# Transposing x for the state update with VectorE and DMAs inside SBUF instead of TensorE

**Profile.** One profiled execution on the slowest core, in us unless ns is written; L12 is line 12 of the kernel. 1 busy time (PEld: TensorE's weight loads), 2 busy tenths in 40 slices (PEclk: granted clock), 3 DMA queues, 4 the chain that ended last, 5 costly groups with the idle time before them and its releaser, 6 DMA issues.

```text
span 866.1 us, 13720 instructions; the slowest of 8 cores (862.3 to 866.1 us)
## 1 busy us (share of the span) xinstructions
PE 842.0 (97%) x5122; PEld 721.0 (83%) x5122; DVE 622.9 (72%) x1118; ACT 508.9 (59%) x754; POOL 295.0 (34%) x350
## 2 busy tenths in 40 slices
PE   5999999999999999999999999999999999999996
PEld 4778878888887888887887889888898989999884
DVE  4868998656977756987759748847964847756565
ACT  6586665775655776656655565646365535455464
POOL 2737881000320000220136418824960896000001
PEclk9999999999999999999999999999999999999999
DMA  8776557777555787554573763682465345675652
GB/s 271 225 235 182 159 164 227 222 250 208 156 147 161 199 284 186 159 161 137 143 203 110 220 179 100 174 286 88 129 220 177 120 147 170 180 250 191 192 172 73
DMA packets 50898, 157.19 MB, mean 181 GB/s; under 512 B 4848, under 2 KB 13456, under 8 KB 50832
## 3 DMA queue, kind: packets, MB, share of 16 engines
q1 hardware_dynamic: 48480, 148.94, 57.5%
q10 hardware_dynamic: 2352, 7.37, 2.7%
HBM read 144.72 MB, written 11.57 MB: 180 GB/s over the span
## 4 chain that ended last, share of the span: by engine, by line
PE 82%; DVE 8%; ACT 4%; issue 2%; DMA 2%; SPq 0%; ACTq 0%; DVEq 0%
PE bank L1423 25%; PE bank L1425 24%; PE bank L1424 24%; PE bank L1588 3%; DVE conv_out L1182 2%; DMA w_again<-in_units 1%; DMA xin<-in_x 1%; DVE m L1252 1%; PE bank L1622 1%; PE bank L1651 1%; PE bank L1535 1%; PE bank L1640 1%; ACT conv_out L889 1%; ACT L895 1%; ACT cbuf L888 1%
## 5 line engine op out<-in xcount | busy, mean ns | idle before, releaser
L1423 PE MATMUL bank<-h_hi,w_hi 128*128 128x512 f32 (+2 forms) x920 | 336.1, 365 | 2.2 <-ACT zps L960 1.8
L1425 PE MATMUL bank<-h_hi,w_lo 128*128 128x512 f32 (+2 forms) x920 | 329.5, 358 | 0.0
L1424 PE MATMUL bank<-h_lo,w_hi 128*128 128x512 f32 (+2 forms) x920 | 328.7, 357 | 0.0
L753 POOL TENSOR_TENSOR w_lo<-w_raw,w_hi 128x256 fp32r<-128x256 f32 x288 | 247.4, 892 | 205.0 <-ACT w_hi L799 204.9
L1423 PEld LDWEIGHTS bank<-h_hi,w_hi 128*128 128x128 f32 x920 | 174.3, 190 | 28.3 <-ACT zps L960 2.0
L1425 PEld LDWEIGHTS bank<-h_hi,w_lo 128*128 128x128 f32 x920 | 174.2, 189 | 25.7
L1424 PEld LDWEIGHTS bank<-h_lo,w_hi 128*128 128x128 f32 x920 | 174.6, 190 | 22.6
L1182 DVE SCALAR_TENSOR_TENSOR conv_out<-cbuf,par,conv_out 128x512 f32<-128x512 f32 x160 | 128.5, 803 | 69.6 <-ACT conv_out L889 64.2
L799 ACT ACTIVATE w_hi<-w_raw 128x1024 fp32r<-128x1024 f32 x114 | 119.8, 1056 | 63.6 <-DMA w_raw<-in_units 59.4
L762 POOL TENSOR_TENSOR h_lo<-xch,h_hi 128x256 fp32r<-128x256 f32 x48 | 42.2, 899 | 236.4 <-ACT h_hi L834 236.4
L895 ACT ACTIVATE conv_out<-conv_out,par 128x512 f32<-128x512 f32 x80 | 57.7, 722 | 91.1 <-DVE conv_out L1186 90.8
(11 more groups left out here) (236 smaller groups left out, 1247.1 us busy)
## 6 DMA issues: line engine op xcount, KB each, us to landing
w_raw<-in_units SPq DMA_DIRECT2D x114, 512.0 KB, 3.7
w_again<-in_units SPq DMA_DIRECT2D x60, 512.0 KB, 4.9
w_lo<-lo_scratch SPq DMA_DIRECT2D x60, 512.0 KB, 6.1
lo_scratch<-w_lo SPq DMA_DIRECT2D x20, 512.0 KB, 6.0
xch<-in_x_channels SPq DMA_DIRECT2D x12, 512.0 KB, 7.7
xrows<-in_x ACTq DMA_DIRECT2D x12, 512.0 KB, 7.6
m<-acs_scratch SPq DMA_DIRECT2D x8, 512.0 KB, 9.8
xin<-in_x SPq DMA_DIRECT2D x4, 512.0 KB, 7.6
```

Source lines behind the costliest of these rows:

```text
L753: last = pool.tensor_tensor(w_lo[s][:, part], w_raw[s][:, part], w_hi[s][:, part].bitcast(F32), ALU.subtract)
L1423: pe.matmul(dst, lh, rh, start=start, stop=False)
L1424: pe.matmul(dst, lh, rl, start=False, stop=False)
L1425: return pe.matmul(dst, ll, rh, start=False, stop=stop)
```

**Old kernel.**

| | before |
|---|---|
| median of 3 runs | 867.47 us |
| profiled execution, its own time | 867.9 us |
| span of its slowest core | 866.1 us |
| TensorE matmul busy | 842.0 us (97%) |
| VectorE busy | 622.9 us (72%) |
| ScalarE busy | 508.9 us (59%) |
| GpSimd busy | 295.0 us (34%) |
| granted TensorE clock | 9 tenths or more in all 40 slices |

**Computes.**

```python
xbc = jax.nn.silu(causal_depthwise_conv(xbc, conv_w[i], conv_b[i]))
x_ssm, b_ssm, c_ssm = jnp.split(xbc, [D_INNER, D_INNER + SSM_GROUPS * D_STATE], axis=-1)
...
xdt = x * dtc[..., None]
a_cs = jnp.cumsum(a_dt, axis=2)
decay_to_end = jnp.exp(a_cs[:, :, -1:] - a_cs).astype(dtype)
states = jnp.einsum("bclgn,bclgep->bcgepn", bc, xdt * decay_to_end[..., None])
```

**Modification.** In blocks 0 to 2 the x tiles are no longer transposed by TensorE. VectorE transposes each tile inside its 32x32 blocks into the buffer xt. Then 16 DMAs per group, eight issued by SyncE and eight by ScalarE, each of 32 partitions and 64 KB, put the blocks in their places in the buffer xp: 1 MB per group, 12 MB in all. The order of channels within a group is then another one, by which the columns of the state matmuls are permuted; the addition into the state puts it right with a strided view. VectorE scales xp in place, in four pieces per group, and the split into high and low parts is done in the same pieces. The state matmuls of a group come two slots later than before. B's transposition stays on TensorE, and so does all of the last block. The convolution stays as it is. To make room, xp shares its bytes with xdd_lo, and xt takes the place of a buffer that is used in the last block.

```diff
 STRIP = 32
+TURNS = T // STRIP
+BLOCKS_IN = P // STRIP
 STATE_BANK = (4, 5)
...
         order += due.get((i, "silu"), []) + due.get((i, "group state"), []) + due.get((i, "tr"), [])
+        order += due.get((i, "turn"), [])
         if slot[0] == "project":
...
             due[i + 1, "silu"] = [("silu", b, g, t)]
-            due[i + 2, "tr"] = [("cb", g) if t == "C" else ("tr", b, g, t)]
-            if b < LAST:
-                due[i + 2, "parts"] = [("bt_parts", b, g) if t == "B" else ("xdd_parts", b, g, t)]
+            if b == LAST or t == "B":
+                due[i + 2, "tr"] = [("cb", g) if t == "C" else ("tr", b, g, t)]
+            if b < LAST and t == "B":
+                due.setdefault((i + 4, "parts"), []).append(("bt_parts", b, g))
+            elif b < LAST:
+                if (b, g) == (0, 0) or t == GT - 1:
+                    due.setdefault((i + 1, "turn"), []).append(("turn", b, g, t))
+                elif t == GT - 2:
+                    due[i + 2, "turn"] = [("turn", b, g, t)]
+                else:
+                    due.setdefault((i + 3 - t, "parts"), []).append(("turn", b, g, t))
                 if t == GT - 1:
-                    due[i + 4, "group state"] = [("state_mm", b, g, t), ("state", b, g)]
+                    for a in range(BLOCKS_IN):
+                        at = (i + 6, "turn_out") if a % 2 == 0 else (i + 1, "parts")
+                        due.setdefault(at, []).append(("turn_out", b, g, a))
+                    for n in range(2):
+                        pair = (2 * n, 2 * n + 1)
+                        due.setdefault((i + 3 + n, "turn"), []).extend([("xdd_scale", b, g, a) for a in pair])
+                        due.setdefault((i + 3 + n, "parts"), []).extend([("xdd_parts", b, g, a) for a in pair])
+                    if (b, g) == (LAST - 1, GROUPS - 1):
+                        due[i + 5, "group state"] = [("state_mm", b, g, t), ("state", b, g)]
+                    else:
+                        due[i + 6, "group state"] = [("state_mm", b, g, t)]
+                        due.setdefault((i + 7, "parts"), []).append(("state", b, g))
             elif t in X_TILES:
...
             order.append((consumer[slot[0]],) + slot[1:])
+        order += due.get((i, "turn_out"), [])
         order += due.get((i, "parts"), []) + due.get((i, "state"), []) + after.get(slot, [])
...
         c_ch = [sb(f"c_ch{s}", [P, OWN]) for s in range(2)]
-        bt = [sb(f"bt{s}", [P, T]) for s in range(2)]
+        bt_at = base[0]
+        base[0] += 2 * KB
+        bt = [None, sb("bt1", [P, T])]
         assert base[0] - conv_at >= 16 * KB
...
         p_lo = sb("p_lo", [P, PLE // P, OWN], F32R, at=xdd_at + 2 * KB)
+        xt = sb("xt", [P, TURNS, GT, STRIP], at=bt_at)
+        assert base[0] - bt_at >= 8 * KB
         own_at = base[0]
...
         yt = sb("yt", [P, GC])
-        cbs = [sb(f"cbs{s}", [P, OC, P]) for s in range(2)]
+        base[0] += 2 * KB
...
         xdd_lo = sb("xdd_lo", [P, NC, GC], F32R, at=own_at + 8 * KB)
+        xp = sb("xp", [P, NC, GC], at=own_at + 8 * KB)
         assert base[0] - own_at >= 16 * KB
...
         late_at = base[0]
+        cbs = [sb(f"cbs{s}", [P, OC, P], at=late_at + (6 + s) * KB) for s in range(2)]
+        bt[0] = sb("bt_first", [P, T], at=late_at + 11 * KB)
         y_out = sb("y_out", [P, OC, DM])
...
+        turn_in = [sig(f"turn_in{a}", [s[:2] for s in stages("turn_out") if s[2] == a], 16 * BLOCKS_IN)
+                   for a in range(BLOCKS_IN)]
...
+        turned = sig("turned", stages("turn"))
+        xdd_scaled = sig("xdd_scaled", stages("xdd_scale"))
...
+        def strip(n):
+            return slice(n * STRIP, (n + 1) * STRIP)
+        def by_turn(ap):
+            return ap.rearrange("p c (t i) -> p c t i", i=STRIP)
...
                             .then_inc(rows_in[g % 2].sem, 16)
+                elif kind == "turn_out" and args[2] % 2 == 0:
+                    b, g, a = args
+                    if a == 0:
+                        sp.wait_ge(turned.sem, turned.at(b, g, GT - 1))
+                        if group_before(b, g, 1):
+                            sp.wait_ge(state_psum.sem, state_psum.at(*group_before(b, g, 1), GT - 1))
+                    src = xt[strip(a)].rearrange("p (c r) t i -> p c r (t i)", r=BLOCKS_IN)
+                    for r in range(BLOCKS_IN):
+                        sp.dma_start(xp[strip(r), :, chunk(a)], src[:, :, r]).then_inc(turn_in[a].sem, 16)
                 elif kind == "x2_load":
...
                         if before >= 0 and CONVS[before][2] != "C":
-                            act.wait_ge(tr_psum.sem, tr_psum.at(*CONVS[before]))
+                            done = tr_psum if CONVS[before][0] == LAST or CONVS[before][2] == "B" else turned
+                            act.wait_ge(done.sem, done.at(*CONVS[before]))
                             if CONVS[before][2] == "B" and CONVS[before][0] == LAST:
...
                     act.activation(bt_hi[g % 2][:], bank[BANK["tr", b, g, "B"]][:], ACT.Copy).then_inc(bt_hi_done.sem, 1)
+                elif kind == "turn_out" and args[2] % 2:
+                    b, g, a = args
+                    if a == 1:
+                        act.wait_ge(turned.sem, turned.at(b, g, GT - 1))
+                        if group_before(b, g, 1):
+                            act.wait_ge(state_psum.sem, state_psum.at(*group_before(b, g, 1), GT - 1))
+                    src = xt[strip(a)].rearrange("p (c r) t i -> p c r (t i)", r=BLOCKS_IN)
+                    for r in range(BLOCKS_IN):
+                        act.dma_start(xp[strip(r), :, chunk(a)], src[:, :, r]).then_inc(turn_in[a].sem, 16)
                 elif kind == "xdd_parts":
-                    b, g, t = args
-                    act.wait_ge(xdd_full.sem, xdd_full.at(b, g, t))
-                    if t == 0 and group_before(b, g, 1):
+                    b, g, a = args
+                    act.wait_ge(xdd_scaled.sem, xdd_scaled.at(b, g, a))
+                    if a == 0 and group_before(b, g, 1):
                         act.wait_ge(state_psum.sem, state_psum.at(*group_before(b, g, 1), GT - 1))
-                    act.activation(xdd_hi[:, :, chunk(t)], by_chunk(xdd[X_TRS.index(args) % 2]), ACT.Copy)\
+                    act.activation(xdd_hi[:, :, chunk(a)], xp[:, :, chunk(a)], ACT.Copy)\
                         .then_inc(xdd_hi_done.sem, 1)
...
                     act.wait_ge(tr_psum.sem, tr_psum.at(b, g, t))
+                    if g == 1:
+                        for arrived in turn_in:
+                            act.wait_ge(arrived.sem, arrived.at(LAST - 1, GROUPS - 1))
                     if g >= 2:
...
                     if n >= 2:
-                        done = xdd_lo_done if X_TRS[n - 2][0] < LAST else state_psum
-                        dve.wait_ge(done.sem, done.at(*X_TRS[n - 2]))
-                    nw = NC - 1 if b == LAST else NC
-                    if b == LAST:
-                        if g and t == 0:
-                            dve.wait_ge(y_diag_psum.sem, y_diag_psum.at(g - 1, OC - 1))
-                        cols = chunk(t)
-                        for c in range(OC):
-                            ps = src[:, PC + c]
-                            dve.tensor_tensor(heads(xdt[:, c, cols]), ps, per_head(tok_dt[:, c, hh], HD), ALU.mult)
-                            dve.tensor_tensor(heads(xsk[:, c, cols]), ps, per_head(dskip[:, hh], HD), ALU.mult)
+                        dve.wait_ge(state_psum.sem, state_psum.at(*X_TRS[n - 2]))
+                    nw = NC - 1
+                    if g and t == 0:
+                        dve.wait_ge(y_diag_psum.sem, y_diag_psum.at(g - 1, OC - 1))
+                    cols = chunk(t)
+                    for c in range(OC):
+                        ps = src[:, PC + c]
+                        dve.tensor_tensor(heads(xdt[:, c, cols]), ps, per_head(tok_dt[:, c, hh], HD), ALU.mult)
+                        dve.tensor_tensor(heads(xsk[:, c, cols]), ps, per_head(dskip[:, hh], HD), ALU.mult)
                     weight = w_tok[b % 2][:, 0:nw, hh].unsqueeze(3).to_broadcast([P, nw, HT, HD])
...
+                elif kind == "turn":
+                    b, g, t = args
+                    dve.wait_ge(silu_done.sem, silu_done.at(b, g, t))
+                    if t == 0 and group_before(b, g, 1):
+                        for arrived in turn_in:
+                            dve.wait_ge(arrived.sem, arrived.at(*group_before(b, g, 1)))
+                    dve.transpose(xt[:, :, t], conv_dst(b, g, t)[:].rearrange("p (n i) -> p n i", i=STRIP))\
+                        .then_inc(turned.sem, 1)
+                elif kind == "xdd_scale":
+                    b, g, a = args
+                    part = by_turn(xp[:, :, chunk(a)])
+                    of = w_tok[b % 2][:, :, g * HG:(g + 1) * HG].rearrange("p c (t h) -> p c t h", h=HT)
+                    weight = of[:, :, :, a * STRIP // HD].unsqueeze(3).to_broadcast([P, NC, GT, STRIP])
```

(20 more changed lines are left out.)

**Effect.** Slower: a run takes 5.1% more time than it did.

| | before | after |
|---|---|---|
| median | 867.38 us (4 runs) | 911.81 us (4 runs) |
| range | 866.83 to 869.16 | 910.96 to 913.89 |
| ratio after to before | | 1.0512, 95% interval 1.0489 to 1.0535 |
| span of the slowest core | 866.1 us | 909.9 us |
| TensorE matmul busy | 842.0 us (97%) | 840.8 us (92%) |

The kernel became 44.4 us slower. Of the 43.8 us by which the spans of the slowest cores differ, blocks 0 to 2 have 40.7, and the last block has 4.1: counted to the end of the span it took 437.2 us before and takes 441.3 us after. What comes ahead of block 0 took 0.9 us less.

A forecast was written before the change was run, and what follows sets the result against it. TensorE was taken to bound blocks 0 to 2, with VectorE bounding block 0 after the change. Gains of 14 us in blocks 1 and 2 and nothing in block 0 gave 867.5 - 14 = 853 us, between 845 and 868.

The forecast's parts named there:

- could issue its 96 DMAs without holding anything up: Blocks 0 to 2: ScalarE, busy 35 to 40 us of 60, has room for its 96 DMA issues at no cost.
- The rival: Blocks 0 to 2: DMAs and weights land late, 3 us of waits in each of 12 groups, about 882 us; slower: 0.21.
- 0.44 us per tile: Blocks 1 and 2: each transposed tile taken from TensorE's chain saves 0.44 us, 32 tiles giving 14 us.
- I count nothing for it: Block 0: VectorE becomes the bound, about 60.6 us against TensorE's 56.5, so the possible 7 us are given back.

**Why the prediction was wrong.**

In what follows a slot is the work on one projection tile, a group has five slots and a block four groups; the DMAs are the 16 of a group that bring VectorE's transposed 32x32 blocks to their places in SBUF, eight issued by ScalarE and eight by SyncE.

**The main cause: ScalarE's DMA issues.** The prediction said 853 us, and that ScalarE, with 35 to 40 us of 60 busy, could issue its 96 DMAs without holding anything up. This step failed, and what it left out is the main part of the measured 911.8 us: without ScalarE's issues 35 of the 44 us of loss are gone. Each issue takes 630 ns (median of 96), the eight of a group 5.45 us in one piece, while a slot took 6.65 us before (133 us for 20) and ScalarE has over 4 us of other work in it (85 of 133 us busy). ScalarE works in order, so the copy that frees the projection's bank and the silu that VectorE and TensorE wait for come up to 7 us late. From 25 to 470 us VectorE waits 88 us for ScalarE's step that follows this copy and reads the same bank (38 us before), and TensorE 27 us for that step and the silu (2.4 us before). With ScalarE's half of the DMAs left out from the second group on the kernel took 876.9 us; with SyncE's half, as many bytes and pieces, left out it took 915.1 us (one execution each). Two more runs say the same with all of the traffic in place: with every DMA issued by SyncE it took 891.7 us, and with ScalarE's eight split over two slots 881.2 and 883.2 us, where only the place of four issues per group was changed.

**The share of busy time misled.** The profile before doesn't count DMA issues as busy, and the sum of them, 96 x 0.63 = 60 us, would have fitted into ScalarE's idle time of over 140 us in blocks 0 to 2 (404 less 259.5 us busy). But a slack of some 2.4 us in each slot doesn't take a piece of 5.45 us in one of five, and the buffers between the engines (two projection banks, four conv tiles) didn't hide the rest, as the waits above show. Splitting the piece gave back about 30 us.

**The clock made it dearer.** The prediction had no term for TensorE's clock, which was 1.00 in blocks 0 to 2 before. The mean granted clock is 0.96 in block 0 and 0.98 in blocks 1 and 2 after the change; about 12 us of TensorE's time go to matmuls at the lower level (1.2 GHz), one every 0.43 us and not every 0.23, behind a gap of 3.04 us in one such place. TensorE's idle time in blocks 0 to 2 grew by 40 us.

**The rival named the right side and the wrong mechanism.** The prediction's way to a slower kernel had 882 us, by DMAs inside SBUF that land late and make VectorE wait, and late weights. VectorE waits for none of these DMAs in the list of its waits after the change; one lands 2.4 us (issued by SyncE) or 2.6 us (ScalarE) after its issue, at the median. Late weights are real but second: SyncE's issues take 602 ns each, and with ScalarE's half gone SyncE's half costs 7.7 us (876.9 in one execution against 869.2 without DMAs), with 21 us of ScalarE's waits for weights and, at the start of the last block, TensorE's wait for VectorE's low parts longer by 6.1 us (8.9 against 2.8). Concentrated on SyncE, 10.85 us in one piece, they cost 22.5 us (891.7 against 869.2), with 54 us of waits for weights.

**What TensorE saves: nearly as counted in blocks 1 and 2, lost in block 0 and at the start of the last block.** The prediction counted 0.44 us per tile, so 7 us in each of blocks 1 and 2. With the DMAs left out after the first group, block 1 is 5.7 us shorter than before and block 2 3.0 us; in block 2 TensorE also does all 24 matmuls of the last block's first product now, of which it did three before, some 2.6 us at 0.124 us each, so its saving there is about that of block 1. These 2.6 us should then be missing in the last block, but it takes 1.7 us longer (438.9 against 437.2): TensorE waits there 2.8 us for VectorE's low parts of block 2's last group and 1.4 us for ScalarE's copy. The prediction had no term for this. For block 0 it counted a gain of nothing, as VectorE would be full. Block 0 became 9.2 us longer, even without the DMAs. That step, "I count nothing for it", was mis-sized, and the kernel without DMAs took 869.2 us and not 853. So undisturbed issues alone wouldn't have made the change pay.

What the 9.2 us are is only partly shown. TensorE is idle for 11.7 us of block 0 in that run (1.3 before), and most of its waits are for VectorE's low parts (5.1 us) and ScalarE's copy (4.5 us). VectorE's transposes, cut to a sixteenth, gave back 3.1 us. The scaling got dearer: before, it read its tile from PSUM, and took 683 ns also in block 0; now both inputs lie in SBUF, and it takes 866 ns there at the mean (970 ns in the first group's four calls in the run without DMAs), and 683 ns in block 1. GpSimd is busy for 41.6 of the 60 us from 85 us on, in block 0, and for 3 to 9 us of each 60 in block 1. The subtraction, which had two inputs in SBUF already, shows the same: 1030 ns in block 0 before the change, 681 ns later. The Trainium skill, page "SBUF — State Buffer", section "Who interferes with whom", says that a VectorE instruction with two SBUF inputs contends with a GpSimd instruction that reads SBUF; by that rule, the trace agrees, though no run here took GpSimd's work away. For the 16 pieces of block 0 that is an estimated 16 x 0.18 = 2.9 us of VectorE's time, on an engine that was busy for 55 of 60 us there before. By groups, 7.2 of the 9.2 us stand in the second group of block 0, which took 29.0 us before, 36.2 us without the DMAs and 35.6 us with the transposes cut as well. All runs still issued the first group's 16 DMAs, and these fall into this group; in the run without the others ScalarE issues eight of them in one piece (5.4 us without arithmetic). They are part of the cause: with ScalarE's eight in two slots this group took 33.2 to 33.9 us on the eight cores, and 35.9 to 36.6 us in the run without the later DMAs. That leaves some 4.5 of the 7.2 us, and the rest of block 0, open; the new order of the schedule was never changed alone.

**What to carry to other kernels.**

A DMA issue costs its engine time in order, here 0.6 us for 64 KB in 512-byte pieces, and the profile doesn't count it as busy. Before an engine of a tight loop gets some, multiply by their number per slot and compare this with the slack of that one slot and of the buffers, not with the idle share. If they must be there, put them in small lots behind work already handed over. Moving all of them to another engine only moves the question there: on SyncE they held up the weights, and the kernel took 891.7 us against 881.2 with ScalarE's in two lots. When TensorE sets the time by only a few per cent, work taken from it pays only as far as the next engine has room in that same stage.

**What the runs showed of the hardware.**

- The time of an issue doesn't go by bytes. The 64 KB block DMA took 602 ns of SyncE and 630 ns of ScalarE, the 512 KB load of weights 328 ns of SyncE and that of xrows 365 ns of ScalarE (medians in the kernel after). It hardly depends on the other engine's issuing: SyncE took 587 ns alone, in the run without ScalarE's half. The Trainium skill, page "Perfetto Trace Analysis", section "DMA Instruction — HWDGE (DVE, Sync)", says that the issuing sequencer is free for the next instruction only once the descriptors are generated. By that, the trace agrees: the next activation after the eight issues and two of xrows began 6.7 us after the first of them (187.15 less 180.46 us).
- Beside ScalarE's issues SyncE's traffic cost nothing that shows: leaving out 5.5 MB of 512-byte pieces from SyncE's queue gave 915.1 against 911.8 us. With ScalarE's half gone, the same 5.5 MB and their issues cost 7.7 us (876.9 against 869.2 us).
- VectorE's transpose of 128x512 f32 in 32x32 blocks took 674 ns at the median (661 to 712), as long as a scaling or a subtraction in block 1 (683 and 681 ns), and unlike the scaling it didn't slow down beside GpSimd (683 ns at the mean in block 0).
